# A hybrid SSM and PEER layer in one launch: a ring of eight gather slots that grows to eleven late in the kernel

## The chip, the cores and the metric

One core of a Trainium2 chip runs the whole layer in one launch. The metric is the device time in microseconds (us) of one execution; the times given are medians of several runs.

## The reference, cut to what matters

640 tokens (128 of a context, 512 latents) of width 1024 pass through a mixer (a diagonal SSM beside a short convolution, one output projection) and then through a product-key expert retrieval, `peer`. The change is about the second part:

```python
def block(xb):                                   # 128 tokens, 5 blocks in all
    q = (xb @ w_query).reshape(128, 8, 2, 128)   # 8 heads, two halves
    s = einsum("thse,sne->thsn", q, sub_keys)    # 128 keys a half
    s1, i1 = top_k(s[:, :, 0], 16)
    s2, i2 = top_k(s[:, :, 1], 16)
    top, pos = top_k(s1 + s2 over all 256 pairs, 16)
    idx = i1 * 128 + i2 at pos                   # 16 experts a token and head
    gate = softmax(top)
    hid = einsum("thkd,td->thk", expert_u[idx], xb)
    act = gelu(hid) * gate
    return einsum("thk,thkd->td", act, expert_v[idx])
```

All data is float32. Per token 128 experts are read, each with a row of `expert_u` and one of `expert_v`, 1024 elements each. The two rows lie side by side in one table row of 8 KB, so one gather for 128 tokens moves 1 MB, and there are 5 x 8 x 16 = 640 of them.

## The kernel before, in words

**Stages.** The front (modulation, the SSM's matrices and scans, the context's mixer) has no gathers. Then `for G in range(NALL)` runs over 40 heads, eight for each of five blocks of 128 tokens; the first block is the context. The latents' own mixer (`latent_front(n)`, n from 0 to 52) is woven into the first seven heads, one piece for each pair of experts; its last matmul of the output projection (L964 for m = 7) is piece n = 44, in the sixth head (G = 5). Heads are counted from G = 0 here, and gathers from 0 to 639: gather j belongs to G = j // 16 and k = j % 16.

**One gather.** GpSimd issues it (L1890) into slot `k % SLOTS` of `rows`, eight slots of 2048 elements in the buffer r1. VectorE waits for the slot's semaphore `row_in` and forms the dot product of the first half with the token (L1707, `dot`, in place). After two dots ScalarE applies the gelu (L1258), VectorE multiplies by the gate (L1716) and spreads the two weights into `wgt` (L1719, `weigh`). TensorE then adds the second halves of the two rows, weighted, into PSUM (L846, `add_rows`) and increments `v_done` by one for each row. That frees the slot: GpSimd's next gather into it waits for `v_done`. The pair's `weigh` stands in VectorE's program one dot behind the pair.

**Indices.** The 16 experts of head G + 1 are found while head G runs: VectorE's stages of the top-k (L1648 to L1693) stand between the dots k = 0 to 8 of head G, and the indices are out (`topk_done`) just before the dot k = 8.

**Queries.** For the context's heads TensorE forms one query at a time (L781). The latents' queries (`query_lat`, L814) take 512 tokens at once: for each of eight heads two halves of eight matmuls with 512 columns. They stand at the pairs g = 4 and g = 5 of the heads G = 6 to 13, each ahead of that pair's `add_rows`; the scores (L823) are at g = 6. ScalarE takes the results to SBUF (L1243, L1250) in the same in-order stream as the gelus. The weights of a query, 1 MB of `w_query`, come over SyncE's queue (L443) into the one buffer `wqb`; the load for the next head waits for the second half of this one.

**Order.** Every engine's stream is written out by hand, and each runs in order. GpSimd does little besides the gathers.

```python
for k in range(TOPK):
    pool.wait_ge(v_done, G * TOPK + (k + 1))
    pool.nop(nofuse=True)
    G_.indirect_dma_start(rows[:, k % SLOTS, :], None, table, ...)
```

(`v_done` begins at SLOTS here, so the wait is for the row eight gathers back.)

Of the kernel before, what the change touches and what calls it, by code (L numbers as in the profile page):

```python
# [41 lines left out]
SLOTS = 8  # L42
TG = 32
# [18 lines left out]
NCOL = COL_OG + KD  # L62

# [16 lines left out]
def build(nc, xT, condT, cols, w_mod, w_u, w_tiles, w_o, ssm, bc, dskip, skT, w_query, table, y_out, st_out, kfull):  # L80
    ctx = ExitStack()
    with ctx:
# [3 lines left out]
        def sem(name):  # L86
            return ctx.enter_context(nc.semaphore(name))
# [9 lines left out]
        def part(r, a, n):  # L97
            return r[:, a:a + n]
# [58 lines left out]
        rows = part(r1, 0, SLOTS * 2 * D).rearrange("p (s x) -> p s x", s=SLOTS)  # L157
# [19 lines left out]
        x1tok = part(mix_r, 0, 1024)  # L177
        g2row = part(mix_r, 1024, 1024)
        sqtok = part(mix_r, 2048, 1024)
        ytail = part(mix_r, 3072, 1024)  # L180
# [49 lines left out]
        ld_dsk = sem("ld_dsk")  # L230
        ld_sk = sem("ld_sk")
        ld_woa = sem("ld_woa")
        ld_wob = sem("ld_wob")
        ld_wob0 = sem("ld_wob0")
        ld_xc = sem("ld_xc")
        ld_xl = sem("ld_xl")
        ld_wq0 = sem("ld_wq0")
# [13 lines left out]
        ld_cc = sem("ld_cc")  # L251
# [103 lines left out]
        row_in = [sem(f"row_in{i}") for i in range(SLOTS)]  # L355
# [18 lines left out]
        def _(sp):  # L374
# [23 lines left out]
            sp.dma_start(bcs[:, 2:4], bc[:, 2:4]).then_inc(ld_cc, 16)  # L398
            sp.dma_start(dsk[0:NCH, :], dskip).then_inc(ld_dsk, 16)
            sp.dma_start(sk[:, :, :], skT).then_inc(ld_sk, 16)  # L400
# [18 lines left out]
            sp.dma_start(wqa, w_query[:, :, 0:DQ]).then_inc(ld_wq0, 16)  # L419
# [3 lines left out]
            sp.dma_start(woA, w_o[:, 0:4, :, :]).then_inc(ld_woa, 16)  # L423
# [3 lines left out]
            sp.dma_start(woB[:, 2:4, :, :], w_o[:, 6:8, :, :]).then_inc(ld_wob0, 16)  # L427
# [54 lines left out]
        def _(pe):  # L482
# [91 lines left out]
            pe.wait_ge(ld_dsk, 16)  # L574
# [185 lines left out]
            pe.wait_ge(ld_woa, 16)  # L760
            pe.wait_ge(ld_wob0, 16)
# [23 lines left out]
            def first_query():  # L785

                pe.wait_ge(ld_wq0, 16)
# [48 lines left out]
            def add_rows(G, g):  # L836

                b = G // HEADS
                if G % HEADS == 0 and g == 0:
                    pe.wait_ge(h2c_ready, NH2 * (b + 1))  # L840
                pe.wait_ge(wgt_ready, NPR * G + g + 1)
                for h in range(2):
                    for e in range(2):
                        k = 2 * g + e
                        to = TG * ((k + 2 * h) % NTG)
                        last = mm(bank[ACC[b % 2][h]][to:to + TG, :], wgt[:, g % 2, e, :], rows[:, k % SLOTS, D + h * 512:D + (h + 1) * 512],  # L846
                                  start=(G % HEADS == 0 and k < NTG), stop=(G % HEADS == HEADS - 1 and k >= TOPK - NTG))
                        if h:
                            last.then_inc(v_done, 1)
# [178 lines left out]
            pe.wait_ge(ld_sk, 16)  # L1028
# [52 lines left out]
        def _(act):  # L1081
# [200 lines left out]
            def take_sums(b):  # L1282

                act.wait_ge(v_done, (b + 1) * HEADS * TOPK + SLOTS)
# [116 lines left out]
        def _(dve):  # L1401
# [92 lines left out]
            dve.wait_ge(ld_cc, 16)  # L1494
# [206 lines left out]
            def dot(G, par, k):  # L1701

                s, tg = k % SLOTS, k % NTG
                if G % HEADS == 0 and k < NTG:
                    dve.wait_ge(h2c_ready, G // HEADS * NH2 + tg + 2)
                dve.wait_ge(row_in[s], G * 32 + (k // SLOTS + 1) * 16)
                V.tensor_tensor_reduce(rows[:, s, 0:D], rows[:, s, 0:D], h2r[tg], 1.0, 0.0, ALU.mult, ALU.add,  # L1707
                                       hid[:, par, k:k + 1]).then_inc(dot_done, 1)

            def weigh(G, par, g):  # L1710
# [6 lines left out]
                if n >= 2:  # L1717
                    dve.wait_ge(v_done, 2 * (n - 1) + SLOTS)
# [114 lines left out]
            dve.wait_ge(v_done, NALL * TOPK + SLOTS)  # L1833
# [21 lines left out]
        def _(pool):  # L1855
# [27 lines left out]
            pool.sem_inc(v_done, SLOTS)  # L1883
# [71 lines left out]
```

## Time and profile before

| | |
|---|---|
| median of 3 runs | 1960.12 us (1955.56 to 1962.29) |
| span of the profiled execution | 1954.5 us |
| its own time | not given apart from the span; the fastest of the three runs is 1.1 us above it |
| VectorE busy | 1423.2 us (73%) |
| TensorE busy, matmuls | 1197.1 us (61%) |
| GpSimd busy | 717.9 us (37%) |
| gathers, share of 16 DMA engines | 671.13 MB, 83.8% |
| waits for gathers on VectorE | 292.8 us |
| waits of GpSimd for `add_rows` | 891.0 us |

A share of 1.00 or a little above in the windows below means that all 16 DMA engines were busy all the time (packets overlap by a per cent or two). GB/s alone does not tell this, since packets smaller than the gathers' 8 KB move fewer bytes in the same time.

### The profile page before, as it was taken

How to read it: one execution, taken by the hardware profiler on the slowest of the kernel's cores; microseconds unless marked ns; L12 is line 12 of the kernel's file. 1: busy time of each engine (PE TensorE's matmuls, PEld its weight loads, DVE VectorE, ACT ScalarE, POOL GpSimd, SP SyncE). 2: the span in 40 equal slices, each digit the busy share in tenths (PEclk: the TensorE clock that was granted, in tenths of full speed). 3: DMA queues.
4: the chain of work that ended last, by engine and by line, in shares of the span. 5: the costliest groups of instructions: out<-in, count | busy, mean ns of one | idle time of the engine just before them, and what ended most of it. 6: DMA issues, size and time to landing. Idle time of an engine off the chain costs nothing.

```text
span 1954.5 us, 22601 instructions
## 1 busy us (share of the span) xinstructions
PE 1197.1 (61%) x7716; PEld 476.1 (24%) x7716; DVE 1423.2 (73%) x3894; ACT 373.2 (19%) x845; POOL 717.9 (37%) x666
## 2 busy tenths in 40 slices
PE   6999888999767767774553434453444454444434
PEld 3569544444322322220110000111000011111001
DVE  8978557777766776667777777777777678877775
ACT  5242431221122111111211011121111111211010
POOL 0000233333333333334444444444444444344442
PEclk9999999999878777775755555565555565555555
DMA  8556799999999999999999999999999999999996
GB/s 347 179 196 220 275 358 401 373 396 415 401 368 374 404 414 401 397 401 393 421 421 422 419 410 416 412 412 412 416 413 415 417 412 415 415 410 419 412 409 254
DMA packets 126243, 745.91 MB, mean 382 GB/s; under 512 B 12128, under 2 KB 34912, under 8 KB 40624
## 3 DMA queue, kind: packets, MB, share of 16 engines
q0 software_dynamic: 92160, 671.13, 83.8%
q1 hardware_dynamic: 33968, 73.35, 10.5%
q8 instruction: 60, 0.98, 0.2%
q14 instruction: 55, 0.45, 0.1%
HBM read 741.78 MB, written 2.65 MB: 381 GB/s over the span
## 4 chain that ended last, share of the span: by engine, by line
DMA 33%; PE 30%; DVE 24%; issue 10%; ACT 1%; SPq 0%; DVEq 0%; POOL 0%; POOLq 0%; ACTq 0%
DMA r<-table,gidx 29%; DVE r L1707 8%; PE bank L846 7%; PE bank L814 6%; PE bank L951 3%; DMA r<-w_query 3%; PE bank L964 2%; PE bank L543 2%; DMA r<-w_u 2%; PE bank L781 1%; DVE wgt L1719 1%; DVE i L1649 1%; DVE r L1675 1%; DVE i L1655 1%; DVE r L1650 1%
## 5 line engine op out<-in xcount | busy, mean ns | idle before, releaser
L1890 POOL DMA_INDIRECT r<-table,gidx x640 | 709.7, 1109 | 1053.1 <-PE bank L846 891.0
L1707 DVE CUSTOM_DVE_ANT_0 r<-r 128x1024 f32<-128x1024 f32 x640 | 780.3, 1225 | 310.4 <-DMA r<-table,gidx 292.8
L846 PE MATMUL bank<-r,wgt 128*32 128x512 f32 x2560 | 532.2, 916 | 711.3 <-DVE wgt L1719 692.2
L846 PEld LDWEIGHTS bank<-r,wgt 128*32 128x32 f32 x2560 | 61.3, 130 | 1078.5 <-DVE wgt L1719 1011.3
L1258 ACT ACTIVATE r<-r 128x2 f32<-128x2 f32 x320 | 65.1, 204 | 1033.3 <-DVE r L1707 1016.4
L814 PE MATMUL bank<-hT_r,r 128*128 128x512 f32 x256 | 120.1, 624 | 0.9 <-ACT hT_r L1112 0.9
L1716 DVE TENSOR_TENSOR r<-r 128x2 f32<-128x2 f32 x320 | 50.1, 157 | 68.5 <-ACT r L1258 68.5
L1719 DVE TENSOR_TENSOR wgt<-fold,r 128x64 f32<-128x64 f32 x320 | 72.0, 225 | 11.1
L814 PEld LDWEIGHTS bank<-hT_r,r 128*128 128x128 f32 x256 | 50.0, 200 | 75.1 <-issue 75.1
L1258 ACT ACT_TABLE_LOAD x51 | 65.4, 1283 | 0.9
L964 PE MATMUL bank<-mix_r,r 128*128 128x512 f32 x128 | 61.0, 619 | 0.0
L951 PE MATMUL bank<-hT_r,r 128*128 128x512 f32 x128 | 60.8, 619 | 0.0
L832 PEld LDWEIGHTS bank<-r,ident 128*32 128x32 f32 x1280 | 43.0, 139 | 46.6 <-DVE r L1686 39.8
L1707 DVE DVE_READ_ACCUMULATOR2_ANT r<- 128x1 f32 x640 | 52.8, 83 | 0.0
L1254 ACT ACT_TABLE_LOAD x40 | 51.3, 1283 | 0.7
L871 PE MATMUL bank<-mix_r,modrow 128*128 128x512 f32 x80 | 47.4, 730 | 3.2 <-ACT r L1273 1.9
L832 PE MATMUL bank<-r,ident 128*32 128x8 f32 x1280 | 46.7, 195 | 1.5 <-DVE r L1686 1.5
L1648 DVE MAX8 r<-r 128x8 f32<-128x128 f32 x80 | 19.3, 284 | 23.8 <-ACT r L1250 15.9
L1875 POOL MEMSET r<- 128x2048 f32 x1 | 1.8, 1812 | 92.8 <-DVE sv L1506 92.8
L1254 ACT ACTIVATE r<-r,small 128x16 f32<-128x16 f32 x40 | 12.3, 308 | 114.8 <-DVE pos L1668 114.8
L543 PE MATMUL bank<-hT_r,r 128*128 128x512 f32 x64 | 32.5, 654 | 2.2 <-DMA r<-w_u 2.2
L781 PE MATMUL bank<-hT_r,r 128*128 128x128 f32 x224 | 29.3, 288 | 6.5 <-DMA r<-w_query 6.5
(356 smaller groups left out, 1438.5 us busy)
## 6 DMA issues: line engine op xcount, KB each, us to landing
r<-w_mod SPq DMA_DIRECT2D x24, 1024.0 KB, 8.2
r<-w_query SPq DMA_DIRECT2D x15, 1024.0 KB
r<-table,gidx POOLq DMA_INDIRECT x640, 11.7
r<-w_tiles SPq DMA_DIRECT2D x12, 512.0 KB, 8.2
x_r<-w_tiles SPq DMA_DIRECT2D x10, 512.0 KB, 5.9
hT_r<-xT SPq DMA_DIRECT2D x4, 640.0 KB, 5.9
r<-w_u SPq DMA_DIRECT2D x1, 2048.0 KB, 29.9
r<-w_o SPq DMA_DIRECT2D x1, 2048.0 KB, 10.9
```

Of the source, the lines that this page charges most:

```text
L543: last = mm(bank[m][:, :], wu[:, k, m * P:(m + 1) * P], hT[:, k, CTX:T], start=(k == 0), stop=(k == KD - 1))
L814: last = mm(bank[2 + h][:, :], wqb[:, k, h * P:(h + 1) * P], hT[:, k, CTX:T], start=(k == 0), stop=(k == KD - 1))
L832: last = mm(bank[3][TG * s:TG * s + TG, 8 * tg:8 * tg + 8], ident[:, TG * tg:TG * tg + TG], gi[:, :, 4 * s:4 * s + 4], start=True, stop=True)
L846: last = mm(bank[ACC[b % 2][h]][to:to + TG, :], wgt[:, g % 2, e, :], rows[:, k % SLOTS, D + h * 512:D + (h + 1) * 512], start=(G % HEADS = ...
L951: last = mm(bank[(4, 5, 7)[r]][:, :], wtl[(tile + 2) % 3][:, k, :], hT[:, k, CTX:T], start=(k == 0), stop=(k == KD - 1))
L964: last = mm(bank[OUT_BANK[m % 3]][:, :], woA[:, m % 4, k, :], mixl[:, k, :], start=(k == 0), stop=(k == KD - 1))
L1254: A(e16, top, ACT.Exp, bias=small[:, 0:1], accum_out=small[:, 1:2]).then_inc(exp_done, 1)
L1258: A(gel[:, par, 2 * g:2 * g + 2], hid[:, par, 2 * g:2 * g + 2], ACT.Gelu_apprx_tanh).then_inc(gelu_done, 1)
L1707: V.tensor_tensor_reduce(rows[:, s, 0:D], rows[:, s, 0:D], h2r[tg], 1.0, 0.0, ALU.mult, ALU.add, hid[:, par, k:k + 1]).then_inc(dot_done, 1)
L1716: wl(tt(a, a, gate[:, par, 2 * g:2 * g + 2], ALU.mult))
L1719: tt(wgt[:, g % 2, :, :], fold[:, :].rearrange("p (a m) -> p a m", a=1).broadcast_to([P, 2, TG]), a.rearrange("p (g m) -> p g m", m=1).bro ...
L1890: G_.indirect_dma_start(rows[:, k % SLOTS, :], None, table, bass.IndirectOffsetOnAxis(gidx[:, e, k:k + 1], 0)).then_inc(row_in[k % SLOTS], 16)
```

## The change

`SLOTS` stays 8 and `LATE = 3` slots are added, usable from gather `LATE_AT = 6 * 16 + 4 = 100` on. They lie in places of the buffers r2 and mix_r that held weights of the output projection and the latents' mixer output. `slot_ring` works out at build time, for each gather, the slot (the one used longest ago among those that are open), how often it has been used, and which gather used it before. The first gather into each new slot waits for `zol_mm` at 8, which the output projection's last matmul sets. The tail's scratch moves from mix_r to hT_r. To have three more semaphores for the slots, five loads that had one each now share: `ld_cd` (the SSM's C matrices and the skip weights), `ld_wo` (two parts of the output projection), `ld_first` (the sub-keys and the first query's weights). The head start of `v_done` by SLOTS is gone, from its waits too.

```diff
+LATE = 3
+LATE_AT = 6 * TOPK + 4
...
+def slot_ring(total):
+
+    last, slot, use, prev = {}, [], [], []
+    for j in range(total):
+        s = min(range(SLOTS + LATE if j >= LATE_AT else SLOTS), key=lambda i: last.get(i, i - SLOTS - LATE))
+        slot.append(s)
+        use.append(slot.count(s))
+        prev.append(last.get(s))
+        last[s] = j
+    return slot, use, prev
...
-        rows = part(r1, 0, SLOTS * 2 * D).rearrange("p (s x) -> p s x", s=SLOTS)
+        rows = [part(r1, 2 * D * i, 2 * D) for i in range(SLOTS)] + [part(r2, 2 * D, 2 * D), part(mix_r, 0, 2 * D), part(mix_r, 2 * D, 2 * D)]
+        SLOT, USE, PREV = slot_ring(NBLK * HEADS * TOPK)
...
-        x1tok = part(mix_r, 0, 1024)
-        g2row = part(mix_r, 1024, 1024)
-        sqtok = part(mix_r, 2048, 1024)
-        ytail = part(mix_r, 3072, 1024)
+        x1tok = part(hT_r, 0, 1024)
+        g2row = part(hT_r, 1024, 1024)
+        sqtok = part(hT_r, 2048, 1024)
+        ytail = part(hT_r, 3072, 1024)
...
-            sp.dma_start(bcs[:, 2:4], bc[:, 2:4]).then_inc(ld_cc, 16)
-            sp.dma_start(dsk[0:NCH, :], dskip).then_inc(ld_dsk, 16)
-            sp.dma_start(sk[:, :, :], skT).then_inc(ld_sk, 16)
+            sp.dma_start(bcs[:, 2:4], bc[:, 2:4]).then_inc(ld_cd, 16)
+            sp.dma_start(dsk[0:NCH, :], dskip).then_inc(ld_cd, 16)
+            sp.dma_start(sk[:, :, :], skT).then_inc(ld_first, 16)
...
-                dve.wait_ge(row_in[s], G * 32 + (k // SLOTS + 1) * 16)
-                V.tensor_tensor_reduce(rows[:, s, 0:D], rows[:, s, 0:D], h2r[tg], 1.0, 0.0, ALU.mult, ALU.add,
+                dve.wait_ge(row_in[SLOT[j]], USE[j] * 16)
+                V.tensor_tensor_reduce(row, row, h2r[tg], 1.0, 0.0, ALU.mult, ALU.add,
                                        hid[:, par, k:k + 1]).then_inc(dot_done, 1)
...
                 for k in range(TOPK):
-                    pool.wait_ge(v_done, G * TOPK + (k + 1))
+                    j = G * TOPK + k
+                    if PREV[j] is not None:
+                        pool.wait_ge(v_done, PREV[j] + 1)
+                    elif SLOT[j] >= SLOTS:
+                        pool.wait_ge(zol_mm, KD)
                     pool.nop(nofuse=True)
-                    G_.indirect_dma_start(rows[:, k % SLOTS, :], None, table,
-                                          bass.IndirectOffsetOnAxis(gidx[:, e, k:k + 1], 0)).then_inc(row_in[k % SLOTS], 16)
+                    G_.indirect_dma_start(rows[SLOT[j]], None, table,
+                                          bass.IndirectOffsetOnAxis(gidx[:, e, k:k + 1], 0)).then_inc(row_in[SLOT[j]], 16)
```

**GpSimd's stream, the gathers of the heads G = 5 to 7, before** (rows of 15 gathers behind the one that waits for the indices; DMA names the target buffer without its number, so r1 and r2 both read r; `v_done` is the count of added rows):

```order
L1890 DMA r<-table,gidx 128x2048 [waits topk_done,v_done]
L1890 DMA r<-table,gidx 128x2048 [waits v_done] x15
L1890 DMA r<-table,gidx 128x2048 [waits topk_done,v_done]
L1890 DMA r<-table,gidx 128x2048 [waits v_done] x15
```

**The same stream in the changed kernel**, from the first gather of the seventh head (G = 6) on:

```order
L1904 DMA r<-table,gidx 128x2048 [waits topk_done,v_done]
L1904 DMA r<-table,gidx 128x2048 [waits v_done] x3
L1904 DMA r<-table,gidx 128x2048 [waits zol_mm]
L1904 DMA mix_r<-table,gidx 128x2048 [waits zol_mm] x2
L1904 DMA r<-table,gidx 128x2048 [waits v_done] x9
L1904 DMA mix_r<-table,gidx 128x2048 [waits topk_done,v_done]
L1904 DMA mix_r<-table,gidx 128x2048 [waits v_done]
L1904 DMA r<-table,gidx 128x2048 [waits v_done] x9
```

No gather has moved; the fifth to seventh of the head go to the new slots and wait for `zol_mm` alone, and every `v_done` behind them is the row eleven gathers back, not eight. The wait for indices stands at each sixteenth gather as before.

**TensorE's stream where `zol_mm` reaches 8, in the changed kernel** (G = 5; L857 is `add_rows`, L975 the output projection, L792 a query of the context, L914 sums of squares):

```order
L857 MATMUL bank<-r,wgt 32x512 [waits wgt_ready]
L857 MATMUL bank<-r,wgt 32x512 x3
L975 MATMUL bank<-mix_r,r 128x512 [waits wol_in3,x1l_ready]
L975 MATMUL bank<-mix_r,r 128x512 x3
L792 MATMUL bank<-hT_r,r 128x128 [waits sc_ev,ld_wq]
L792 MATMUL bank<-hT_r,r 128x128 x7
L857 MATMUL bank<-r,wgt 32x512 [waits wgt_ready]
L857 MATMUL bank<-r,wgt 32x512 x3
L975 MATMUL bank<-mix_r,r 128x512 x4
L914 MATMUL bank<-ones,r 128x1 [waits sql_ready]
```

The last L975 row raises `zol_mm` to 8. TensorE's whole stream is in the order of before, line numbers apart.

## Rows read from the trace of the kernel before

**Rows 1.** Windows: before the late slots, the latents' query heads, the rest:

```profile
core 0: us, PE busy (x) PEld busy (x) DVE busy (x) ACT busy (x) POOL busy (x), PEclk, DMA share, GB/s
213.00:505.00 292.00, 264.31 (x1340) 127.00 (x1339) 198.80 (x539) 74.62 (x139) 105.55 (x95) 0.97 0.99 391
505.00:905.00 400.00, 278.74 (x1348) 106.10 (x1350) 276.84 (x772) 76.78 (x177) 151.99 (x142) 0.76 0.98 392
905.00:1925.00 1020.00, 451.97 (x2568) 102.07 (x2560) 761.18 (x2115) 144.66 (x349) 450.44 (x403) 0.55 1.01 415
```

**Rows 2.** Chain that ended last, at the last gather:

```profile
1925.60 11.74 DMA r<-table,gidx
```

**Rows 3.** Timeline of GpSimd at gathers 100 and 102:

```profile
518.71 0.94 POOL L1890 DMA_INDIRECT r<-table,gidx  x1 [0.30 <-issue]
...
523.73 0.94 POOL L1890 DMA_INDIRECT r<-table,gidx  x1 [2.31 <-PE bank L846]
```

**Rows 4.** Windows: the stretches of 505 to 905 us with idle DMA engines:

```profile
540.00:570.00 30.00, 24.47 (x88) 9.09 (x80) 14.93 (x40) 7.09 (x16) 11.61 (x10) 0.83 0.89 338
600.00:660.00 60.00, 47.20 (x220) 19.34 (x212) 37.48 (x104) 13.85 (x35) 21.24 (x21) 0.89 0.96 372
740.00:750.00 10.00, 8.90 (x44) 4.08 (x42) 3.47 (x10) 1.92 (x6) 4.49 (x4) 1.00 0.95 336
780.00:790.00 10.00, 10.00 (x35) 3.48 (x34) 3.86 (x8) 1.31 (x4) 2.29 (x2) 1.00 0.96 371
830.00:840.00 10.00, 7.84 (x42) 3.54 (x40) 3.74 (x16) 1.92 (x6) 3.51 (x5) 1.00 0.97 350
870.00:890.00 20.00, 14.29 (x65) 5.49 (x64) 11.37 (x40) 4.09 (x10) 7.48 (x7) 0.87 0.87 334
```

**Rows 5.** Timeline of TensorE, first latent query head: start us, us:

```profile
546.65 8.84 PE L814 MATMUL bank<-hT_r,r 128*128 128x512 f32 x16 [0.95 <-ACT hT_r L1112]
555.42 1.07 PE L846 MATMUL bank<-r,wgt 128*32 128x512 f32 x8
556.41 7.13 PE L814 MATMUL bank<-hT_r,r 128*128 128x512 f32 x16
...
592.59 7.03 PE L814 MATMUL bank<-hT_r,r 128*128 128x512 f32 x16
```

**Rows 6.** Timeline of VectorE over the same stall:

```profile
556.25 0.16 DVE L1716 TENSOR_TENSOR r<-r 128x2 f32<-128x2 f32 x1 [5.03 <-ACT r L1258]
...
564.31 0.16 DVE L1716 TENSOR_TENSOR r<-r 128x2 f32<-128x2 f32 x1 [5.35 <-ACT r L1258]
```

**Rows 7.** Timeline of GpSimd over the same stall:

```profile
547.75 1.81 POOL L1890 DMA_INDIRECT r<-table,gidx  x1 [0.30 <-issue]
557.26 1.35 POOL L1890 DMA_INDIRECT r<-table,gidx  x1 [7.71 <-PE bank L846]
```

**Rows 8.** VectorE's waits for gathers behind stalls, stretches from 565, 609, 699, 833 us:

```profile
DVE r L1707 <- DMA r<-table,gidx: 1.0, 1, 1.0
...
DVE r L1707 <- DMA r<-table,gidx: 0.4, 1, 0.4
...
DVE r L1707 <- DMA r<-table,gidx: 1.7, 2, 1.0
...
DVE r L1707 <- DMA r<-table,gidx: 0.5, 1, 0.5
```

**Rows 9.** Instructions of L964 from 505 to 515 us: duration ns min/median/max, first and last start:

```profile
L964 PE MATMUL bank<-mix_r,r x12: 592/592/697, 504.8 to 512.5; 128*128 128x512 f32 x12
```

**Rows 10.** Chain that ended last, at its wait for a query's weights; then SyncE's timeline:

```profile
225.68 26.98 DMA r<-w_query
...
563.58 0.54 SPq L443 DMA_DIRECT2D r<-w_query  x1
```

**Rows 11.** DMA issues of the page: KB each, median us from issue to landing:

```profile
r<-table,gidx POOLq DMA_INDIRECT x640, 11.7
```

More of the change, by code:

```diff
@@ L229, in build @@
         ld_wu = sem("ld_wu")
-        ld_dsk = sem("ld_dsk")
-        ld_sk = sem("ld_sk")
-        ld_woa = sem("ld_woa")
+        ld_wo = sem("ld_wo")
         ld_wob = sem("ld_wob")
-        ld_wob0 = sem("ld_wob0")
         ld_xc = sem("ld_xc")
         ld_xl = sem("ld_xl")
-        ld_wq0 = sem("ld_wq0")
+        ld_first = sem("ld_first")
         ld_wq = sem("ld_wq")
@@ L250, in build @@
         cp_ready = sem("cp_ready")
-        ld_cc = sem("ld_cc")
+        ld_cd = sem("ld_cd")
         bb_ready = sem("bb_ready")
@@ L354, in build @@
         wtl_in = [sem(f"wtl_in{i}") for i in range(3)]
-        row_in = [sem(f"row_in{i}") for i in range(SLOTS)]
+        row_in = [sem(f"row_in{i}") for i in range(SLOTS + LATE)]
         NPR = TOPK // 2
@@ L418, in _ @@
             sp.wait_ge(m_mm, 2)
-            sp.dma_start(wqa, w_query[:, :, 0:DQ]).then_inc(ld_wq0, 16)
+            sp.dma_start(wqa, w_query[:, :, 0:DQ]).then_inc(ld_first, 16)
             for q in range(8, 10):
@@ L422, in _ @@
             sp.wait_ge(mod_mm, 24)
-            sp.dma_start(woA, w_o[:, 0:4, :, :]).then_inc(ld_woa, 16)
+            sp.dma_start(woA, w_o[:, 0:4, :, :]).then_inc(ld_wo, 16)
             for q in range(10, 12):
@@ L426, in _ @@
             sp.wait_ge(zc_mm, 10)
-            sp.dma_start(woB[:, 2:4, :, :], w_o[:, 6:8, :, :]).then_inc(ld_wob0, 16)
+            sp.dma_start(woB[:, 2:4, :, :], w_o[:, 6:8, :, :]).then_inc(ld_wo, 16)
             sp.wait_ge(zc_mm, 12)
@@ L573, in _ @@
                 turn_input(e)
-            pe.wait_ge(ld_dsk, 16)
+            pe.wait_ge(ld_cd, 32)
             pe.wait_ge(u_ev, KS)
@@ L758, in out_ctx @@
                         last.then_inc(zoc_mm, 1)
-            pe.wait_ge(ld_woa, 16)
-            pe.wait_ge(ld_wob0, 16)
+            pe.wait_ge(ld_wo, 32)
             out_ctx(True, range(KS), 1)
@@ L785, in first_query @@
             def first_query():
-                pe.wait_ge(ld_wq0, 16)
+                pe.wait_ge(ld_first, 32)
                 for k in range(KD):
@@ L845, in add_rows @@
                         to = TG * ((k + 2 * h) % NTG)
-                        last = mm(bank[ACC[b % 2][h]][to:to + TG, :], wgt[:, g % 2, e, :], rows[:, k % SLOTS, D + h * 512:D + (h + 1) * 512],
+                        last = mm(bank[ACC[b % 2][h]][to:to + TG, :], wgt[:, g % 2, e, :], rows[SLOT[G * TOPK + k]][:, D + h * 512:D + (h + 1) * 512],
                                   start=(G % HEADS == 0 and k < NTG), stop=(G % HEADS == HEADS - 1 and k >= TOPK - NTG))
@@ L1026, in turn_last @@
                         last.then_inc(pt_mm, 1)
-            pe.wait_ge(ld_sk, 16)
             first_query()
@@ L1282, in take_sums @@
             def take_sums(b):
-                act.wait_ge(v_done, (b + 1) * HEADS * TOPK + SLOTS)
+                act.wait_ge(v_done, (b + 1) * HEADS * TOPK)
                 if b:
@@ L1493, in _ @@
             ct = tv.rearrange("p (q j c) -> p q j c", q=4, j=Q + 1)
-            dve.wait_ge(ld_cc, 16)
+            dve.wait_ge(ld_cd, 32)
             for q4 in range(0, NQ, 4):
@@ L1701, in dot @@
             def dot(G, par, k):
-                s, tg = k % SLOTS, k % NTG
+                j, tg = G * TOPK + k, k % NTG
+                row = rows[SLOT[j]][:, 0:D]
                 if G % HEADS == 0 and k < NTG:
                     dve.wait_ge(h2c_ready, G // HEADS * NH2 + tg + 2)
-                dve.wait_ge(row_in[s], G * 32 + (k // SLOTS + 1) * 16)
-                V.tensor_tensor_reduce(rows[:, s, 0:D], rows[:, s, 0:D], h2r[tg], 1.0, 0.0, ALU.mult, ALU.add,
+                dve.wait_ge(row_in[SLOT[j]], USE[j] * 16)
+                V.tensor_tensor_reduce(row, row, h2r[tg], 1.0, 0.0, ALU.mult, ALU.add,
                                        hid[:, par, k:k + 1]).then_inc(dot_done, 1)
@@ L1717, in weigh @@
                 if n >= 2:
-                    dve.wait_ge(v_done, 2 * (n - 1) + SLOTS)
+                    dve.wait_ge(v_done, 2 * (n - 1))
                 tt(wgt[:, g % 2, :, :], fold[:, :].rearrange("p (a m) -> p a m", a=1).broadcast_to([P, 2, TG]),
@@ L1832, in _ @@
             fl(V.tensor_copy(eyes[:, 1, 64:P], ident[:, 0:64]))
-            dve.wait_ge(v_done, NALL * TOPK + SLOTS)
+            dve.wait_ge(v_done, NALL * TOPK)
             for h in range(2):
@@ L1882, in _ @@
                            ident[:, :].rearrange("p (g s i) -> p g s i", g=NTG, s=1).broadcast_to([P, NTG, 4, TG])).then_inc(consts, 1)
-            pool.sem_inc(v_done, SLOTS)
             for G in range(NALL):
```

## The prediction

> **What bounds the kernel now.** I read the windows first, then the timelines of three engines around the deepest hole in the transfers, then the waits and the chain. The windows [rows 1] split the gathers into three parts. From 905 us to the last gathers the DMA share is 1.01: all engines of the DMA are busy, 403 gathers take 1020 us, so one takes 2.53 us, and nothing but fewer bytes can shorten this part. The chain ends with a gather and what follows it [rows 2]. From 505 to 905 us the share is 0.98. That is the part on which the change acts: the late slots open at gather 100, which is issued at 518.71 us [rows 3]. What lies before it keeps eight slots.
>
> A share 0.03 under the full 1.01 over 400 us is 12 us in which DMA engines stood idle (rounded shares leave it between 8 and 16). The finer windows find it in few places [rows 4]: 0.12 of 30 us, 0.05 of 60, 0.06, 0.05 and 0.04 of 10 each, and 0.14 of 20, which is 3.6 + 3.0 + 0.6 + 0.5 + 0.4 + 2.8 = **10.9 us**. Since everything behind 905 us is a full stream of transfers, each of these microseconds that goes is one off the end, as long as the stream stays full behind it.
>
> Why do they stand idle? TensorE works through the latents' query at 546.65 us, 16 matmuls for 8.84 us, lets one pair of rows through, and goes on for 7.13 us [rows 5]. Meanwhile ScalarE waits for it with the query's result, the gelus are queued behind that in ScalarE's stream, and VectorE waits for them 5.03 and 5.35 us [rows 6]. No rows are added, no slot comes free, and GpSimd issues nothing between 547.75 and 557.26 us [rows 7]. The gathers in flight run out. The same happens in eight heads, G = 6 to 13, with holes of different depth.
>
> **The change part by part.**
>
> *Three slots more.* At a stall GpSimd can be three gathers further on. Three gathers are 3 x 2.53 = 7.6 us of transfers. The deepest holes are 3.6 and 2.8 us long, so each is covered by itself. But the holes also add up. TensorE, ScalarE and VectorE run a cycle of their own in these heads: the two halves of the query, the scores, the top-k between nine dots, the weights, and the next query. The second query starts at 592.59 us, 45.9 us behind the first [rows 5]. More slots help this cycle only where VectorE waits for a gather inside it. DMA, relieved of its holes, gets ahead of the cycle, and it can be ahead by no more than the ring allows. So the gain has two terms. One is the lead that DMA has gained when the last stall ends, at most **7.6 us**. The other is what the cycle itself gets shorter. Behind the stalls VectorE's waits for gathers are 1.0, 0.4, 1.7 and 0.5 us in four stretches [rows 8], and 0.4 once more in a fifth, 4.0 us in all; some of it lies behind the last pair that the next query waits for, where it is hidden, and I take half, **2.0 us**. (Below, this term is bounded by 0 and 4.0.)
>
> *The indices.* They are not sooner than before: the gathers of head G + 1 still wait for `topk_done` just before the dot k = 8 of head G. With eight slots this wait was rarely last, since slot k = 0 was freed only after it. With eleven, the slot for gather 0 of the next head is freed after row 5, before the indices. So at this point the ring is worth nine or ten slots, and DMA can run dry if VectorE is slow there. I allow **1.0 us** of lead lost, an estimate; the bounds are 0 and one slot, 2.5 us.
>
> *The first use.* `zol_mm` reaches 8 with the last L964, which starts at 512.5 us [rows 9], 6 us before gather 100 is issued even now [rows 3]. The wait costs nothing. Gather 102 can go right behind gather 101, not at 523.73.
>
> *Shared semaphores and moved scratch.* The parts of `ld_wo` and of `ld_first` were awaited at the same place before, too. Those of `ld_cd` are issued one right behind the other, and the second is 160 KB, under a sixth of a gather's 1 MB, so a wait for both ends at most 0.4 us later (2.53 / 6); VectorE waits for the first a good while after the issue, so I take 0. The tail's scratch changes its place only. The head start of `v_done` cancels out. VectorE, TensorE, ScalarE and SyncE keep their instructions and their order.
>
> *The sum.* 7.6 + 2.0 - 1.0 = **8.6 us**, under the 10.9 us that can be had at all. Against the profiled execution that is 1954.5 - 8.6 = 1945.9 us of span; against the median of the runs, which is 5.6 us above this span, **1951.5 us**. With every bound at its best the idle time limits the gain, 10.9 to 12 us; at its worst the lead is worth about half, 4 us, and the cycle nothing.
>
> *The weights of the next query.* Here a new wait could arise. The load is issued when the second half of a query is done, at 563.58 us [rows 10], and is needed at 592.59 us [rows 5]: 29.0 us. Right behind a stall few gathers are in flight, and the load has DMA nearly to itself. In the changed kernel it does not. A load of the same size beside a ring of gathers that had just been filled took 26.98 us [rows 10]. That still leaves 2 us, so I cost it at 0, but it is the tightest margin of all. The Trainium skill (DMA: Bandwidth & Descriptors, SWDGE vs HWDGE vs iDMA) says that each DMA engine goes round robin between the queues that the two kinds of issue feed. By that rule a longer queue of gathers would not delay the load beyond what a never empty one does, and the margin would stay at 2 us; were it first come, first served instead, three more gathers ahead would make it late. No run here shows which holds.
>
> **The rivals.**
>
> *More: the whole idle time goes.* If VectorE's waits on gathers all lie on the cycle, the cycle shortens by 4 us and the lead adds 7.6, which is capped by the idle time: 1960.1 - 11.5 = 1948.6 us. For it: the stall's first hole is covered entirely. Against it: the cycle has little slack in most heads.
>
> *Little: the compute cycle holds DMA back.* From stall to stall the cycle may be the bound, and DMA's lead may be eaten again by the gate of the indices, or the ring may never be filled because DMA has hardly any spare time in a cycle. Then idle time only moves, and what remains is about a third of the lead, 2.5 us, or the 4 us above: 1956 to 1958 us, which is no difference that a measurement can tell. For it: eight stalls in a row, and windows in between with the share at 0.95 to 0.97 even where a stall isn't deep [rows 4]. Against it: these holes mean spare time of DMA, and 10.9 us of it is more than 7.6. That the new slots open late or do nothing belongs here too, and gives 1960; the order of GpSimd's stream speaks against it.
>
> *Slower: the query's weights come late.* Seven loads lie between the eight queries. If a load beside the fuller ring lands later than the query needs it, TensorE waits in front of `add_rows`, and the cycle, which has no slack, gets longer by that time seven times. The margin is 2.0 us at 26.98 us of landing. With the three extra gathers ahead of it in full, 26.98 + 7.6 = 34.6 us, it would be 5.6 us late; seven times that is 39 us, less the 8.6 gained: 1990 us. A lateness of 3 us gives 1960.1 + 21 - 8.6 = 1972 us. It decides against the kernel from (8.6 + 5.9) / 7 = 2.1 us of lateness, a landing of 31 us. For it: the one landing that the chain shows is near the limit. Against it: as soon as TensorE waits, the ring runs dry and the load has DMA to itself, which limits the damage.
>
> **How the numbers follow.** Runs of this kernel lie within 0.17% of their middle, and a comparison can tell about 0.3%, 5.9 us, from no change: faster means below 1954.2 us. Chances: the forecast (gain of 6 to 11 us) 0.50; more, 0.17; little, 0.26; slower by late weights 0.07. The two first, 0.67, are faster; the third is the same; the last is slower with 0.06 and 0.01 of it within the bound. The likeliest is 1951.5 us. The range begins at 1946.5 (12 us gained and 1.6 us for the spread of medians) and ends at 1958.5 us, which takes in nearly all of the third case and leaves out the slower one.
>
> **What would show it right or wrong.** Right: the share from 505 to 905 us rises to 1.00 or 1.01 and the holes at 550 and 880 us are gone; gathers take longer from issue to landing (from a median of 11.7 us [rows 11] to about 18); the last gather is issued 8 us earlier; VectorE's waits of 5 us for the gelus stay, since TensorE's queries haven't moved. The starts of L814's counterpart stay about 45 us apart, a little under. Wrong by *little*: holes of the same total in other places, and GpSimd waiting for the indices (L1693's counterpart) rather than for added rows. Wrong by *slower*: TensorE's queries waiting for a DMA of `w_query`, several us seven times. Wrong altogether: a gather rate behind 905 us other than 2.53 us, in either direction, since then the depth of the queue would change what DMA delivers; the windows at 1.01 speak against it.

## The result and the profile after

The changed kernel takes 1944.37 us (6 runs, 1940.80 to 1948.72) against 1959.82 us for the kernel before on the same chip (6 runs, 1950.79 to 1962.44): a ratio of 0.9928 with a 95% interval of 0.9910 to 0.9946. That is 14.1 us of 1959.8 (10.6 to 17.6), where 8.6 was forecast. The time lies 2.1 us below the range. A second set of runs, further down, gives 0.9927 (0.9901 to 0.9953).

The profiled execution has a span of 1939.0 us and a time of its own of 1940.8 us; before, the span was 1954.5 us. So the two profiled executions are 15.5 us apart.

The windows of the changed kernel, the latents' query heads and then the rest, answer to [rows 1]:

```profile
core 0: us, PE busy (x) PEld busy (x) DVE busy (x) ACT busy (x) POOL busy (x), PEclk, DMA share, GB/s
505.00:905.00 400.00, 280.11 (x1353) 104.08 (x1356) 279.20 (x787) 77.41 (x180) 162.46 (x149) 0.75 1.00 406
905.00:1905.00 1000.00, 442.78 (x2536) 99.17 (x2528) 749.59 (x2091) 143.86 (x345) 444.47 (x396) 0.55 1.01 418
```

The share went from 0.98 to 1.00, and in the same 400 us 149 gathers are issued, not 142 (some of the seven more only fill the new slots). Behind 905 us one gather takes 1000 / 396 = 2.53 us as before. The stalls are still there, and of their deeper holes one is left. Windows of the changed kernel at the first stall, at the context's last and the latents' first block, and at the last stall, answering to [rows 4]:

```profile
535.00:565.00 30.00, 24.60 (x88) 9.29 (x88) 15.09 (x37) 8.66 (x18) 10.70 (x10) 0.81 1.01 418
580.00:650.00 70.00, 57.12 (x266) 23.93 (x263) 45.41 (x122) 13.97 (x34) 25.71 (x24) 0.85 1.00 398
865.00:885.00 20.00, 12.20 (x58) 4.86 (x60) 11.81 (x42) 3.41 (x8) 7.95 (x8) 0.81 0.91 357
```

0.89 became 1.01 and 0.96 became 1.00; the hole at the last stall is 0.10 of 20 us, 2.0 us, after 2.8. GpSimd's timeline of the changed kernel over the first stall shows how:

```profile
539.01 1.74 POOL L1904 DMA_INDIRECT r<-table,gidx  x1 [3.45 <-DVE gidx L1703]
541.05 1.17 POOL L1904 DMA_INDIRECT mix_r<-table,gidx  x1 [0.30 <-issue]
545.56 0.94 POOL L1904 DMA_INDIRECT mix_r<-table,gidx  x1 [3.34 <-issue]
546.81 1.46 POOL L1904 DMA_INDIRECT r<-table,gidx  x1 [0.30 <-issue]
553.70 1.34 POOL L1904 DMA_INDIRECT r<-table,gidx  x1 [5.43 <-PE bank L857]
```

The first row waits for the indices of the next head (L1703), the gate that the prediction spoke of. The next three go out before GpSimd has to wait for added rows, the last of them 3.6 us into TensorE's query block, which starts at 543.21 us; in [rows 5] and [rows 7] the last one went out 1.1 us into the block. GpSimd still waits 5.43 us for added rows, after 7.71 us before, but now gathers are in flight meanwhile: the share is 1.01. VectorE's waits of the changed kernel from 500 to 905 us (us in all, times, the longest; the last row is that of slots in mix_r):

```profile
DVE r L1727 <- ACT r L1268: 85.8, 16, 8.0
DVE r L1658 <- ACT r L1260: 16.0, 8, 3.4
DVE r L1718 <- DMA r<-table,gidx: 4.0, 5, 1.3
DVE mix_r L1718 <- DMA mix_r<-table,gidx: 0.4, 1, 0.4
```

The same rows of the kernel before:

```profile
DVE r L1716 <- ACT r L1258: 45.3, 15, 6.5
DVE r L1707 <- DMA r<-table,gidx: 44.2, 43, 1.5
DVE r L1648 <- ACT r L1250: 15.9, 8, 3.4
```

Waits for gathers fell from 44.2 to 4.4 us, by 39.8, and the waits for the gelus behind TensorE's queries grew from 45.3 to 85.8, by 40.5: VectorE gets to the stall sooner and stands there longer. So most of what VectorE waited for gathers was worth nothing to take away. The gain is elsewhere, and the starts of the query blocks show it. TensorE's first and last latent query in the kernel before, then in the changed one:

```profile
546.65 8.84 PE L814 MATMUL bank<-hT_r,r 128*128 128x512 f32 x16 [0.95 <-ACT hT_r L1112]
...
862.25 8.07 PE L814 MATMUL bank<-hT_r,r 128*128 128x512 f32 x16
```

```profile
543.21 8.70 PE L825 MATMUL bank<-hT_r,r 128*128 128x512 f32 x16 [0.95 <-ACT hT_r L1122]
...
854.42 8.42 PE L825 MATMUL bank<-hT_r,r 128*128 128x512 f32 x16
```

This splits the 15.5 us into three. 3.4 us are there before the first query (546.65 - 543.21). The seven cycles between the first and the last query are 315.6 and 311.2 us, 4.4 us less. From the last query to the end of the span it is 1092.2 and 1084.6 us, 7.7 us less, though nothing there is computed otherwise: this is the lead with which DMA leaves the last stall. At the end, gathers are longer in the queue: the last one is issued 21.6 us earlier (1925.60 - 1903.96) and lands 15.5 us earlier. The page of the changed kernel, to compare with [rows 11], and the last gather of its chain, to compare with [rows 2]:

```profile
r<-w_query SPq DMA_DIRECT2D x15, 1024.0 KB, 16.0
r<-table,gidx POOLq DMA_INDIRECT x542, 17.5
```

```profile
1903.96 17.88 DMA r<-table,gidx
```

### The profile page after: what moved, and what is told of

It reads as the page before. It is cut to its first block, busy times and chain, and to the rows that moved or that the text cites. A ratio compares the mean times of both kernels' runs of the same rounds, so it can differ in the third digit from the quotient of the medians.

```text
span 1939.0 us, 22593 instructions
## 1 busy us (share of the span) xinstructions
PE 1193.7 (62%) x7716; PEld 472.6 (24%) x7716; DVE 1417.4 (73%) x3894; ACT 373.2 (19%) x845; POOL 721.3 (37%) x666
## 3 DMA queue, kind: packets, MB, share of 16 engines
q1 hardware_dynamic: 33968, 73.35, 10.6%
## 4 chain that ended last, share of the span: by engine, by line
DMA 32%; PE 31%; DVE 24%; issue 10%; ACT 1%; POOL 0%; SPq 0%; DVEq 0%; POOLq 0%; ACTq 0%
DMA r<-table,gidx 21%; DMA mix_r<-table,gidx 8%; DVE r L1718 7%; PE bank L857 7%; PE bank L825 6%; PE bank L962 3%; PE bank L975 2%; PE bank L555 2%; DMA r<-w_query 2%; DMA r<-w_u 2%; DVE mix_r L1718 1%; DVE wgt L1730 1%; PE bank L792 1%; DVE i L1659 1%; DVE r L1685 1%
## 5 line engine op out<-in xcount | busy, mean ns | idle before, releaser
L1904 POOL DMA_INDIRECT r<-table,gidx x542 | 603.2, 1113 | 888.1 <-PE bank L857 711.3
L857 PE MATMUL bank<-r,wgt 128*32 128x512 f32 x2168 | 493.6, 912 | 579.3 <-DVE wgt L1730 579.1
L1718 DVE CUSTOM_DVE_ANT_0 r<-r 128x1024 f32<-128x1024 f32 x542 | 658.9, 1224 | 216.4 <-DMA r<-table,gidx 202.2
L857 PEld LDWEIGHTS bank<-r,wgt 128*32 128x32 f32 x2168 | 56.2, 129 | 882.5 <-DVE wgt L1730 843.2
L857 PE MATMUL bank<-mix_r,wgt 128*32 128x512 f32 x392 | 132.6, 982 | 124.0 <-DVE wgt L1730 124.0
L1904 POOL DMA_INDIRECT mix_r<-table,gidx x98 | 109.5, 1118 | 139.1 <-PE bank L857 117.0
L1718 DVE CUSTOM_DVE_ANT_0 mix_r<-mix_r,r 128x1024 f32<-128x1024 f32 x98 | 119.6, 1224 | 42.0 <-DMA mix_r<-table,gidx 39.5
L825 PE MATMUL bank<-hT_r,r 128*128 128x512 f32 x256 | 119.5, 621 | 0.9 <-ACT hT_r L1122 0.9
L975 PE MATMUL bank<-mix_r,r 128*128 128x512 f32 x128 | 60.7, 617 | 0.0
L857 PEld LDWEIGHTS bank<-mix_r,wgt 128*32 128x32 f32 x392 | 14.3, 135 | 187.9 <-DVE wgt L1730 179.9
L962 PE MATMUL bank<-hT_r,r 128*128 128x512 f32 x128 | 59.1, 604 | 0.0
L843 PEld LDWEIGHTS bank<-r,ident 128*32 128x32 f32 x1280 | 44.0, 141 | 46.8 <-DVE r L1696 39.8
## 6 DMA issues: line engine op xcount, KB each, us to landing
r<-w_o SPq DMA_DIRECT2D x1, 2048.0 KB, 10.4
```

The source lines that it names most:

```text
L825: last = mm(bank[2 + h][:, :], wqb[:, k, h * P:(h + 1) * P], hT[:, k, CTX:T], start=(k == 0), stop=(k == KD - 1))
L843: last = mm(bank[3][TG * s:TG * s + TG, 8 * tg:8 * tg + 8], ident[:, TG * tg:TG * tg + TG], gi[:, :, 4 * s:4 * s + 4], start=True, stop=True)
L962: last = mm(bank[(4, 5, 7)[r]][:, :], wtl[(tile + 2) % 3][:, k, :], hT[:, k, CTX:T], start=(k == 0), stop=(k == KD - 1))
L975: last = mm(bank[OUT_BANK[m % 3]][:, :], woA[:, m % 4, k, :], mixl[:, k, :], start=(k == 0), stop=(k == KD - 1))
L1718: V.tensor_tensor_reduce(row, row, h2r[tg], 1.0, 0.0, ALU.mult, ALU.add, hid[:, par, k:k + 1]).then_inc(dot_done, 1)
L1904: G_.indirect_dma_start(rows[SLOT[j]], None, table, bass.IndirectOffsetOnAxis(gidx[:, e, k:k + 1], 0)).then_inc(row_in[SLOT[j]], 16)
```

## The experiments

Five theories were set against each other first. A: the gain is DMA's lead at the last stall's end (2.53 us a slot) and a shorter cycle in the query heads; everything else is chance. B: the shared semaphores and waits written another way give the first 3.4 us. C, D and E deny one or the other of A's two terms or divide them otherwise. The theories H to K came with the later experiments, in whose expectations they are stated.

### No late slot at all

```diff
-LATE_AT = 6 * TOPK + 4
+LATE_AT = 5 * HEADS * TOPK
```

> The changed kernel with the late slots opened for no gather at all: what is left of the change are the shared load semaphores, the moved scratch and the waits written another way. Theory A (the slots alone give the gain; the 3.4 us by which the profiled execution was already ahead before gather 100 were chance): within 2 us of the kernel before, some 1959 to 1961 us. Theory B (the shared semaphores and the new wait order give the first 3.4 us): 1956 to 1957 us, and the 17th gather is issued about 4 us earlier than in the trace of before.

1956.28 us against 1959.76, ratio 0.9988 (0.9973 to 1.0002). That is 2.4 us less by the ratio and 3.5 by the medians; the time itself is the one that B foretold, and the interval just includes no difference. The span of its profile, 1960.7 us, is longer than before's. The kernel was therefore run again in a later set of runs (the row of slots below): 1959.21 against 1959.50, ratio 1.0004 (0.9988 to 1.0020). The mean of the two ratios leaves 0.8 us, and by an estimate from the two intervals up to 3 us could be there; B's 3.4 us lie just outside.

The profiles speak against B more clearly. Its sign, a 17th gather some 4 us earlier than before's (265.77 us), is missing in e1_never: 266.09 us. The 97th gather, the first of the seventh head, is issued at 510.19 us before, at 506.78 in the changed kernel, and at 506.1 to 511.6 us in the eight profiles of e1_never to r_three, kernels that don't differ from the changed one up to there. In f1_half_before (below), which up to there is the kernel before, it is issued at 508.80. The 3.4 us of the first pair of profiles are the spread of the front from execution to execution.

### Deep in the query heads only

```diff
-        s = min(range(SLOTS + LATE if j >= LATE_AT else SLOTS), ...)
+        s = min(range(SLOTS + LATE if LATE_AT <= j < 14 * TOPK else SLOTS), ...)
```

> Eleven slots for the gathers 100 to 223 only, eight again from gather 224, the first of the head behind the last latent query. Theory A (two terms: the cycle of the query heads gets 4.4 us shorter, and DMA leaves the last stall 7.6 us further ahead, which only a ring that stays deep can hold): the second term is lost, a gain of 4 to 6 us, 1954 to 1956 us, with a hole of the DMA engines behind the last stall. Theory C (what counts is that the holes in the query heads are filled; the ring's depth behind them is of no use): as fast as the changed kernel, 1944 to 1947 us.

1952.38 us, ratio 0.9960 (0.9948 to 0.9973): 7.8 us faster than before and, by medians or by ratios, 8.0 or 6.3 slower than with the deep ring to the end. Theory C falls. The time is somewhat below A's 1954 to 1956 us. From its last query (862.57 us) to the end of its span of 1953.8 us it is 1091.2 us, as with eight slots (1092.2 before) and not as in the changed kernel (1084.6). The hole that A foretold is there, too. Windows of this kernel behind its last stall:

```profile
870.00:890.00 20.00, 15.03 (x67) 5.68 (x65) 10.29 (x34) 3.35 (x10) 5.50 (x5) 0.90 0.87 333
890.00:900.00 10.00, 4.20 (x28) 0.87 (x29) 9.37 (x29) 2.64 (x5) 2.29 (x2) 0.50 0.38 135
900.00:910.00 10.00, 5.05 (x46) 1.36 (x47) 7.58 (x20) 0.61 (x3) 5.69 (x6) 0.50 0.98 377
```

and of the changed kernel in its second profile (run r_three below), with eleven slots to the end:

```profile
870.00:890.00 20.00, 12.20 (x59) 4.97 (x61) 11.87 (x41) 3.41 (x8) 8.17 (x8) 0.82 0.89 342
890.00:900.00 10.00, 5.73 (x52) 1.67 (x52) 9.62 (x26) 2.09 (x5) 4.18 (x4) 0.50 1.01 420
```

A share of 0.38 over 10 us is 6.3 us of idle DMA behind the place where the ring shrinks: GpSimd issues 2 gathers there, and the other kernel 4. GpSimd's timeline of this kernel:

```profile
883.89 0.94 POOL L1904 DMA_INDIRECT r<-table,gidx  x1 [0.39 <-issue]
895.56 1.34 POOL L1904 DMA_INDIRECT r<-table,gidx  x1 [10.74 <-PE bank L857]
```

It waits 10.74 us for added rows: the gather issued at 895.56 us is number 232, and it needs the row of number 224, eight back. The lead was there and had to be given back.

### Deep behind the query heads only

```diff
-LATE_AT = 6 * TOPK + 4
+LATE_AT = 16 * TOPK
```

> Eight slots up to gather 255, eleven from gather 256 on, so only behind the query heads, where the DMA engines are busy all the time. Theory A: nothing to win there, 1959 to 1960 us; gathers take longer from issue to landing (about 18 us) and land at the same pace of 2.53 us. Theory D (a longer queue makes DMA itself a little faster or fills small holes, 415 to 418 GB/s): 3 to 7 us faster, 1953 to 1957 us.

1958.13 us, ratio 0.9999 (0.9983 to 1.0016). Where DMA has no hole, depth gives nothing that can be told; of theory D's 3 to 7 us all but the lowest end falls. The page of this kernel shows what depth does there:

```profile
r<-table,gidx POOLq DMA_INDIRECT x570, 17.4
```

Landing takes 17.4 us in place of 11.7, and the time is the same. From the last query to the end it is 1092.8 us.

### One, two and three slots

```diff
-LATE = 3
+LATE = 1
```

(and 2 for the kernel with two slots)

> One late slot in place of three, a ring of nine. Theory A (lead of 2.5 us for each slot, plus what the cycle gets shorter): 2.5 us of lead and 1 to 4 us of cycle, 1953.5 to 1956.5 us. Theory E (the holes are mostly shallower than one gather, so the first slot fills nearly all of them): a gain of 9 us or more, 1950 us or less.

1950.02 us, ratio 0.9947 (0.9929 to 0.9966), 10.4 us faster. That was more than A expected and fitted E. Since the intervals are as wide as the steps, all four numbers of slots were run in one set:

> No late slot, again, as the foot of a row of 0, 1, 2 and 3 late slots on one chip. Theory A: within 2 us of the kernel before. Theory B (shared semaphores give 3 us): 3 us faster.

> One late slot. Theory A (2.5 us of lead a slot, and the 4.4 us of the cycle come with the first slots): 5 to 7 us below the kernel without late slots. Theory E (one slot fills nearly all holes): 9 us or more below it.

> Two late slots. Theory A: 2.5 us below one slot, 8 to 10 us below none. Theory E: no more than 1 us below one slot.

> The changed kernel again, three late slots. Theory A: 2.5 us below two slots, 11 to 13 us below none. Theory E: equal to one slot within 1 us.

| late slots | median, us | ratio to before (95%) | span of the profile | first query | last query | cycles between | last query to the end |
|---|---|---|---|---|---|---|---|
| 0 | 1959.21 | 1.0004 (0.9988 to 1.0020) | 1953.6 | 543.86 | 861.39 | 317.5 | 1092.2 |
| 1 | 1950.99 | 0.9965 (0.9949 to 0.9981) | 1950.4 | 547.46 | 861.13 | 313.7 | 1089.3 |
| 2 | 1947.39 | 0.9944 (0.9923 to 0.9964) | 1944.9 | 544.94 | 858.01 | 313.1 | 1086.9 |
| 3 | 1944.57 | 0.9927 (0.9901 to 0.9953) | 1943.7 | 546.79 | 859.56 | 312.8 | 1084.1 |

TensorE's last query of these four kernels, in this order, is the source of the sixth column:

```profile
861.39 8.02 PE L825 MATMUL bank<-hT_r,r 128*128 128x512 f32 x16
```

```profile
861.13 8.52 PE L825 MATMUL bank<-hT_r,r 128*128 128x512 f32 x16
```

```profile
858.01 8.52 PE L825 MATMUL bank<-hT_r,r 128*128 128x512 f32 x16
```

```profile
859.56 8.51 PE L825 MATMUL bank<-hT_r,r 128*128 128x512 f32 x16
```

The last column is theory A's lead: 2.9, 2.4 and 2.8 us for the first, second and third slot, 8.1 in all, about a gather of 2.53 us each. The profile of e4_one, with 1090.8 us, makes the first slot's share less sure (some 1.4 us in place of 2.9); the sum is firmer. The two profiles of the kernel without late slots and that of before agree on 1091.4 to 1092.2 us, the two of the changed kernel on 1084.1 and 1084.6. In this set 8.2 us of the medians go with the first slot, 3.6 and 2.8 with the next two. The first is more than A's 5 to 7 us and less than E's 9; E's 1 us at most for the second, and none for the third, fall.

The cycles are the other term. With an eight-slot ring up to the last query the seven add up to 315.6 (before), 317.5 and 320.9 (no late slot) and 316.3 us (deep behind the query heads only); with eleven slots to 311.2, 312.8, 314.0 (deep in the query heads only) and 317.2 us (g1_twelve, further down, whose twelfth slot opens only later). These overlap, and the reason lies in the first two cycles. They take 92.9 to 94.7 us with eight slots and 92.8 to 98.0 with eleven, and 98.2 in e4_one, so nothing is gained there. Windows of the first cycle of r_three and of g1_twelve, both with eleven slots:

```profile
546.79:593.17 46.38, 33.58 (x157) 13.04 (x158) 29.87 (x86) 7.69 (x19) 18.32 (x17) 0.80 1.02 415
547.61:597.15 49.54, 36.38 (x157) 14.10 (x157) 31.92 (x89) 7.68 (x19) 20.04 (x18) 0.74 1.02 415
```

The same 157 matmuls keep TensorE busy for 33.6 us at a mean granted clock of 0.80 (1.00 is the full 2.4 GHz) and for 36.4 us at 0.74. In e4_one the first cycle is 49.9 us, at 0.74 as well.

The last five cycles are nearly clear of this (in the sixth and seventh the mean granted clock is 0.73 in all eleven profiles). They add up to 222.4 (before), 223.2, 223.4 and 226.2 us with eight slots, to 218.3, 218.4, 218.7 and 219.2 with eleven, and to 218.6 to 219.0 with nine or ten. The means with eight and eleven are 223.8 and 218.6 us, so the cycle's term is **5.2 us**, and it comes whole with the first slot; here E had half of the truth. (Over all seven cycles the means differ by 3.8 us only, because two of the four kernels with eleven slots had a long first cycle.)

Where it comes from can be read in VectorE's timeline. A query stands behind the `add_rows` of the dots k = 6 and 7, whose `weigh` stands behind the dot k = 8. A wait for a gather holds the next query up only if it lies at a dot up to k = 8. In the last five cycles of the kernel before there are four:

```profile
722.43 1.23 DVE L1707 CUSTOM_DVE_ANT_0 r<-r 128x1024 f32<-128x1024 f32 x1 [0.66 <-DMA r<-table,gidx]
724.99 1.23 DVE L1707 CUSTOM_DVE_ANT_0 r<-r 128x1024 f32<-128x1024 f32 x1 [1.02 <-DMA r<-table,gidx]
814.12 1.23 DVE L1707 CUSTOM_DVE_ANT_0 r<-r 128x1024 f32<-128x1024 f32 x1 [0.37 <-DMA r<-table,gidx]
858.76 1.23 DVE L1707 CUSTOM_DVE_ANT_0 r<-r 128x1024 f32<-128x1024 f32 x1 [0.48 <-DMA r<-table,gidx]
```

These are 2.5 us. In the other three profiles with eight slots they are 5.2 (e1_never), 4.1 (e3_after_query) and 3.8 us (r_zero), and in the seven profiles with nine to eleven slots (the changed kernel, e2_query_only, e4_one, g1_twelve, r_one, r_two and r_three) there is none. In r_one VectorE still waits 19.1 us for gathers from 640 to 860 us, all of it at later dots, and still its late cycles do not depend on them: in r_one, r_two and r_three the last three are 44.35 to 44.39 us long, all nine of them (43.5 to 44.2 in the first profile of the changed kernel), where in before, e1_never and r_zero they are 44.4 to 45.5. So 3.9 of the 5.2 us, on average, are waits at the dots up to k = 8; where the other 1.3 lie stays open.

### Half of each query left out

```diff
-                for k in range(KD):
-                    last = mm(bank[2 + h][:, :], wqb[...], hT[:, k, CTX:T], start=(k == 0), stop=(k == KD - 1))
+                for k in range(KS):
+                    last = mm(bank[2 + h][:, :], wqb[...], hT[:, k, CTX:T], start=(k == 0), stop=(k == KS - 1))
```

The same edit goes into the kernel before (f1_half_before) and into the changed one (f2_half_after). `KS` is half of `KD`, so both leave out the second half of the inputs of each latent query and compute other queries than the layer asks for.

> The kernel before, eight slots, with the latents' queries formed from the first half of their 1024 inputs only (the other half is left out), so that the stall at each query is about 3.6 us twice in place of 7.1 us twice. Theory A (TensorE's query blocks make the holes, and set the cycle of 44.4 us): the holes between 505 and 905 us are gone but for 1 to 3 us, the starts of the query blocks are some 43 us apart, and the time is 1944 to 1949 us without one more slot. Theory H (holes come from the top-k phase, or the gate of the indices): holes stay at 8 us or more, 1952 us or slower.

> The changed kernel, eleven slots, with the same half left out of the latents' queries. Theory A: DMA is busy all the time with eight slots already, so three more give 0 to 4 us over the kernel with half queries and eight slots: 1941 to 1946 us. Theory D (a deeper ring is worth 12 us or more wherever the stalls are): 1934 us or less.

With eight slots: 1940.68 us against 1956.54 of before, ratio 0.9922 (0.9898 to 0.9946), 15.3 us faster without a single slot more. The starts of its query blocks lie 43.8 us apart on average (306.3 us for seven cycles), as A foretold. Its window over the query heads:

```profile
505.00:905.00 400.00, 231.46 (x1237) 81.77 (x1235) 284.48 (x785) 78.97 (x180) 165.88 (x148) 0.69 1.01 407
```

TensorE has 47 us less to do, and the share is 1.01. With eleven slots: 1938.33 us, ratio 0.9909 (0.9885 to 0.9933), 2.4 us below the other, of which the intervals can't tell the size. Both times are about 3 us below what A foretold; so is that of before in this set of runs (1956.54 in place of 1959.8). So the holes come from the length of TensorE's query blocks, and late slots are worth 14 us beside long blocks and 2 or so beside short ones. Theory H falls, and so does D.

### The next query's weights asked for later

```diff
-                    sp.wait_ge(lq_mm, 2 * (u - HEADS))
+                    sp.wait_ge(sc_ev, u)
```

> The changed kernel with each load of a latent query's weights held back until the scores before are in SBUF, about 4 us later. Theory A (landing beside a full ring takes 20 to 25 us of the 28 us there are, so the margin is some 3 us in the tightest heads): TensorE waits for w_query in two to four heads, 1 to 2 us each, and the time is 1945 to 1950 us. Theory I (the margin is wide, since a load gets half of the turns at each DMA engine): no such wait, 1944 us as the changed kernel. Theory J (first come, first served: landing grows with the ring): waits in all seven heads, 1955 us or slower.

1969.47 us, ratio 1.0060 (1.0038 to 1.0081): 12 us slower than before and 25 slower than the changed kernel, as theory J said of the time. A's 1945 to 1950 us and I's 1944 fall. TensorE's timeline, the queries of this kernel that wait:

```profile
597.09 8.77 PE L825 MATMUL bank<-hT_r,r 128*128 128x512 f32 x16 [3.29 <-DMA r<-w_query]
691.98 8.83 PE L825 MATMUL bank<-hT_r,r 128*128 128x512 f32 x16 [2.57 <-DMA r<-w_query]
739.72 9.13 PE L825 MATMUL bank<-hT_r,r 128*128 128x512 f32 x16 [2.62 <-DMA r<-w_query]
789.47 9.85 PE L825 MATMUL bank<-hT_r,r 128*128 128x512 f32 x16 [4.70 <-DMA r<-w_query]
839.32 8.82 PE L825 MATMUL bank<-hT_r,r 128*128 128x512 f32 x16 [4.08 <-DMA r<-w_query]
887.05 8.85 PE L825 MATMUL bank<-hT_r,r 128*128 128x512 f32 x16 [2.98 <-DMA r<-w_query]
```

Six of the seven queries behind the first wait, 2.6 to 4.7 us each, 20.2 us in all. The load is issued 4 to 8 us later behind its query's start than in the changed kernel, in the middle 5.6 us, and it also lands later after its issue. The loads in the latents' query heads, from issue to landing, in the changed kernel, then in this one:

```profile
DMA to landing us min/median/max: 8.0/11.8/25.2
```

```profile
DMA to landing us min/median/max: 23.7/26.6/28.3
```

The load that is issued at the very end of a stall finds few gathers in flight; some 5 us later GpSimd has refilled the ring. Whether the ring's depth or only its being full makes the landing long is shown by the two kernels with half queries, whose DMA is busy all the time. With eight slots, then with eleven:

```profile
DMA to landing us min/median/max: 22.8/26.5/27.0
```

```profile
DMA to landing us min/median/max: 25.4/26.5/26.8
```

The median is the same. In the heads of the context, before any late slot opens, loads take up to 30.8 us in the changed kernel, beside eight slots. So the depth does not make the landing longer; that the stream of gathers never runs dry does. The Trainium skill (DMA: Bandwidth & Descriptors, SWDGE vs HWDGE vs iDMA) says that each DMA engine goes round robin between the queues that the two kinds of issue feed, and these landings agree with it. J's reason, first come, first served, would make the landing grow by three gathers, 7.6 us, and is not borne out, though J's time was. The changed kernel's tightest margin is 2.8 us: a load issued at 738.57 us lands 25.0 us later, and its query starts at 766.33.

### A twelfth slot

```diff
-    s = min(range(SLOTS + LATE if j >= LATE_AT else SLOTS), key=lambda i: last.get(i, i - SLOTS - LATE))
+    open_slots = SLOTS + (LATE if j >= LATE_AT else 0) + (j >= LAST_AT)
+    s = min(range(open_slots), key=lambda i: last.get(i, i - SLOTS - LATE - 1))
...
-    ... part(mix_r, 2 * D, 2 * D)]
+    ... part(mix_r, 2 * D, 2 * D), part(r2, 4096, 2 * D)]
```

(`LAST_AT = 14 * TOPK + 5`; the slot's first gather waits for `lq_mm` at 16.)

> A twelfth slot, from gather 229 on, in the place of the queries' weights once the last latent query has read them; one more pair of loads shares a semaphore. Theory A (lead at the last stall's end is worth 2.5 us a slot, as far as idle time is left then; the trace of the changed kernel shows about 2 us of it there): 1 to 2.5 us faster than the changed kernel, 1942 to 1944 us. Theory K (DMA's lead is used up at eleven slots, or the gate of the indices cuts it off): the same as the changed kernel, 1944 to 1945 us.

1944.72 us, ratio 0.9935 (0.9910 to 0.9960), against 0.9927 and 0.9928 of the changed kernel. From the last query (864.83) to the end of its span of 1947.7 us it is 1082.9 us, 1.2 to 1.7 less than with eleven, as A has it, but the times can't tell it from nothing, as K has it. No run here is a kernel that computes the whole layer and beats the changed one.

## Why the prediction was wrong

The mechanism was right, and one term of its sum was sized too small.

- *Holes from TensorE's query blocks, in which the ring runs dry:* right. Halving the blocks fills the holes without slots.
- *Lead, 3 x 2.53 = 7.6 us:* right. 7.7 us between the first two profiles, 8.1 between 0 and 3 slots of the row, 6 to 8 between the kernel that gives the lead back and the one that keeps it.
- *Cycle, half of 4.0 us, 2.0:* **this step failed.** The term was put at 2.0 us and measures 5.2 as the mean over the profiles, 4.4 in the first pair, and what is beyond 0.4 us of this lies in the last five. Taking half was right in its reason. Of the 4.0 us of waits [rows 8], those at dots up to k = 8 hold a query up, about 2.5 us, and the others are hidden. But the profiled execution of before had the fewest of them. The other three with eight slots had 3.8 to 5.2 us, and 4.0 was no upper bound. About 1.3 us of the term are in no such wait, and their cause stays open.
- *The cap of 10.9 us from the windows* fell as well. Even between the first two profiles the cycles and the lead give 4.4 + 7.7 = 12.1 us, which only the rounding of the shares (8 to 16 us) leaves room for. And the execution that it was read from was a short one: its span of 1954.5 us answers to a time of 1956.3, with the 1.8 us or so that lie between time and span in the recorded runs, against a median of 1959.8. A longer one had bigger holes, as the window of e1_never shows, a share of 0.97 with eight slots:

```profile
505.00:905.00 400.00, 275.09 (x1307) 104.61 (x1306) 271.71 (x756) 76.40 (x175) 152.52 (x140) 0.77 0.97 386
```

- *The gate of the indices, 1.0 us of lead lost:* the wait is there, 3.45 us in the timeline above, but at the last stall's end no lead was missing. 0.
- *The weights of the next query, 0:* right: in the changed kernel no latent query waits for them. The margin of 2 us was well judged, with 2.8 measured, and it was real: some 5 us later in issue cost 25 us. The rival *slower* had the right place.
- *Shared semaphores, moved scratch, first use:* 0, within 3 us.

With the measured terms the sum is 8.1 + 5.2 = 13.3 us; the two sets of runs say 14.1 (10.6 to 17.6) and 14.3 (9.2 to 19.4). What lies between is within the intervals, and whether a us or two of it are due to the shared semaphores stays open. Two of the signs did not come: VectorE's waits for the gelus did not stay but nearly doubled, and the last gather is issued 21.6 us earlier, not 8, because it also lies longer in the queue. Of the rivals, *more* (11.5 us) was nearest in number; its reason, that all of VectorE's waits for gathers lie on the cycle, holds only for those up to the dot k = 8. *Little* fell: the compute cycle does hold DMA back, but the lead at its end stays.

## What to carry to other kernels

Where a chain of computation and a stream of transfers take turns as the bound, a deeper ring can give two separate things: what the chain waited for transfers ahead of the step that closes its cycle, and up to one slot's worth of lead for each slot at the point where the chain stops being the bound, if the ring stays deep from there on. Waits that only move to another cause on the same engine (40 us of them here) are not a gain; measure the chain from one fixed instruction to the next instead, and sort the waits by whether they stand ahead of that instruction. A bound that is read from one profiled execution needs a look at where that execution lies among the runs: holes of a few us differ from one execution to the next by as much. And where the granted clock differs between two executions, cycles of the same program differ too, as the first one does here (46.4 us at 0.80, 49.5 at 0.74).

## What the runs showed of the hardware that was not expected

A load of 1 MB that SyncE issues lands after 22.8 to 27.0 us beside a stream of gathers that never runs dry, with eight slots (f1_half_before) and with eleven alike (25.4 to 26.8, f2_half_after), and after 5.6 us at best when it is issued where the gathers have run dry (r_zero, at 561.70 us). So the moment of issue matters more than the amount: some 5 us of delay at the end of a stall became about 15 us at the landing (a median of 26.6 in place of 11.8). And the pace of the gathers, 2.53 us each, did not change with their number in flight, while the time from issue to landing rose from 11.7 to 17.4 us.
